# In the last norm GpSimd centres the last eight chunks and VectorE applies the scale and shift of the last two

**Profiler page.** The page is one execution under the profiler, slowest core; times in us unless marked ns, Lnnn a source line. Parts: engine busy times, 40 slices in busy tenths (PEclk is TensorE's granted clock), DMA queues, the critical chain, the costliest instruction groups (busy, mean ns, idle before and its releaser), DMA issues.

```text
span 1549.7 us, 36648 instructions
## 1 busy us (share of the span) xinstructions
PE 1506.0 (97%) x15464; PEld 1458.8 (94%) x15464; DVE 913.9 (59%) x1217; ACT 647.7 (42%) x769; POOL 89.8 (6%) x126
## 2 busy tenths in 40 slices
PE   7999999999999999999999999999999999999996
PEld 7999898889889999987999999999999999999995
DVE  4444646458743467763886666666666544444566
ACT  5344343434525444554544344543333333333434
POOL 0000000002244001001000000000000000000000
PEclk9999999999999999999999999999999999999998
DMA  8799789795679967547545554556766655555453
GB/s 303 277 372 342 286 297 362 275 392 203 254 271 343 342 246 260 201 167 264 195 163 181 171 188 165 190 178 215 271 230 244 217 184 172 188 181 176 161 180 117
DMA packets 72528, 365.11 MB, mean 236 GB/s; under 512 B 9073, under 2 KB 10426, under 8 KB 45658
## 3 DMA queue, kind: packets, MB, share of 16 engines
q1 hardware_dynamic: 56962, 310.00, 56.0%
q0 software_dynamic: 13664, 52.31, 9.1%
q10 hardware_dynamic: 1792, 1.20, 0.4%
HBM read 353.20 MB, written 10.47 MB: 235 GB/s over the span
## 4 chain that ended last, share of the span: by engine, by line
PE 87%; DVE 5%; DMA 3%; ACT 2%; issue 2%; SPq 1%; ACTq 0%; DVEq 0%
PE psum_g L556 24%; PE psum_g L557 24%; PE psum_g L558 23%; PE M L2265 4%; DVE wl L540 2%; PE M L2421 1%; ACT wh L535 1%; PE M L556 1%; PE M L557 1%; PE M L558 1%; PE psum_g L2627 1%; PE M L2280 1%; PE M L2290 1%; DMA chain<-state_dn_t 1%; DMA pj<-x_t 1%
## 5 line engine op out<-in xcount | busy, mean ns | idle before, releaser
L556 PE MATMUL psum_g<-xh,wh 128*128 128x264 f32 (+1 forms) x2382 | 695.0, 292 | 5.9 <-issue 2.3
L558 PE MATMUL psum_g<-xh,wl 128*128 128x264 f32 (+1 forms) x2382 | 677.6, 284 | 1.6 <-issue 1.6
L557 PE MATMUL psum_g<-xl,wh 128*128 128x264 f32 (+1 forms) x2382 | 678.2, 285 | 0.0
L540 DVE TENSOR_TENSOR wl<-raw,wh 128x2048 fp32r<-128x2048 f32 (+1 forms) x205 | 461.7, 2252 | 288.6 <-ACT wh L535 287.9
L535 ACT CAST wh<-raw 128x2048 fp32r<-128x2048 f32 (+1 forms) x221 | 414.7, 1876 | 243.2 <-PE psum_g L558 194.6
L556 PEld LDWEIGHTS psum_g<-xh,wh 128*128 128x128 f32 x2382 | 450.9, 189 | 17.6 <-issue 12.5
L557 PEld LDWEIGHTS psum_g<-xl,wh 128*128 128x128 f32 x2382 | 451.3, 189 | 5.2 <-issue 4.9
L558 PEld LDWEIGHTS psum_g<-xh,wl 128*128 128x128 f32 x2382 | 449.6, 189 | 0.0
L556 PE MATMUL psum_g<-gh,wh 128*128 128x264 f32 x704 | 200.4, 285 | 0.4 <-DVE wl L540 0.4
L557 PE MATMUL psum_g<-gl,wh 128*128 128x264 f32 x704 | 199.4, 283 | 0.0
L558 PE MATMUL psum_g<-gh,wl 128*128 128x264 f32 x704 | 199.4, 283 | 0.0
(11 more groups left out here) (475 smaller groups left out, 1696.6 us busy)
## 6 DMA issues: line engine op xcount, KB each, us to landing
raw<-w_t SPq DMA_DIRECT2D x88, 1024.0 KB, 4.9
raw<-w_in_t SPq DMA_DIRECT2D x53, 1024.0 KB, 7.1
kring<-cache_k_t SPq DMA_DIRECT2D x96, 512.0 KB, 6.0
sraw<-cache_k_t SPq DMA_DIRECT2D x32, 512.0 KB, 7.1
raw<-w_out_t SPq DMA_DIRECT2D x16, 1024.0 KB, 5.6
raw<-w2a_t SPq DMA_DIRECT2D x16, 1024.0 KB, 4.9
raw<-w2b_t SPq DMA_DIRECT2D x16, 1024.0 KB, 4.9
raw<-w2c_t SPq DMA_DIRECT2D x16, 768.0 KB, 4.2
```

Of the source, the lines that this page charges most:

```text
L540: eng.tensor_tensor(wl[:, u % 2, 0:nk], raw[:, u % 2, 0:nk], wh[:, u % 2, 0:nk].bitcast(F32), ALU.subtract).then_inc(raw_used, 1)
L556: nc.tensor.matmul(out, hi_w, x_hi(k), start=(k == order[0]), stop=False)
L557: nc.tensor.matmul(out, hi_w, x_lo(k), start=False, stop=False)
L558: last = nc.tensor.matmul(out, lo_w, x_hi(k), start=False, stop=(k == order[-1]))
```

**Timings so far.**

| what | us |
|---|---|
| median of three runs | 1549.36 |
| profiled execution | 1551.47 |
| its span in the trace | 1549.7 |
| TensorE matmuls busy | 1506.0 |
| VectorE busy | 913.9 |
| ScalarE busy | 647.7 |
| GpSimd busy | 89.8 |

**Task.**

```python
def layer_norm(x, g, b):
    xf = x.astype(jnp.float32)
    mu = xf.mean(-1, keepdims=True)
    var = jnp.square(xf - mu).mean(-1, keepdims=True)
    return ((xf - mu) * lax.rsqrt(var + LN_EPS) * g.astype(jnp.float32) + b.astype(jnp.float32)).astype(x.dtype)

def post_norm(x, sub, g, b):
    return layer_norm(ALPHA * x + sub, g, b)
...
        xp = post_norm(xp, swiglu(xp, ffn_w1[l], ffn_w2[l]), ln_g[l, 2], ln_b[l, 2])
        xs = post_norm(xs, swiglu(xs, ffn_w1[l], ffn_w2[l]), ln_g[l, 2], ln_b[l, 2])
```

**Modification.** GpSimd (`pool`) waits for the mean and for the last square and then centres groups 3, 4 and 5 in place. VectorE centres and scales groups 0 to 2 as before, waits for GpSimd at groups 3 to 5 and scales them, and then applies `g` and `b` to the two chunks of group 5 itself; ScalarE leaves that group out. The store of group 5 waits for a semaphore of its own. The steps of VectorE's semaphore are counted on by two in place of one.

```diff
--- before.py
+++ after.py
@@ -453,6 +453,8 @@
         l_act = steps("l_act", ["log", "rstd"] + [f"{n}{g}" for g in range(NG) for n in "ah"])
         l_dve = steps("l_dve", ["mean", "msq", "var", "vmax", "c0", "c1", "n0", "n1", "c2", "n2", "c3", "n3", "c4", "n4", "c5", "n5"])
         l_lo = steps("l_lo", [f"lo{g}" for g in range(NG)])
+        l_pool = steps("l_pool", ["c3", "c4", "c5"])
+        y_last = sem("y_last")
         xk_full, xv_full = sem("xk_full"), [sem(f"xv_full{g}") for g in range(2)]
         m_act, m_dve = (steps(f"m_{e}", [f"{n}{g}" for g in range(PARTS)]) for e, n in (("act", "h"), ("dve", "l")))
         x_pool = steps("x_pool", ["zero"])
@@ -774,7 +776,10 @@
                     for u in range(4):
                         load_unit(sp, i + turn, u, w_tile(a[s2_ + "_t"], i * 4 + u), nk)
             for g, part in enumerate(LN_PARTS):
-                sp.wait_ge(y_ready, g + 1)
+                if g < NG - 1:
+                    sp.wait_ge(y_ready, g + 1)
+                else:
+                    sp.wait_ge(y_last, 1)
                 sp.dma_start(o["y"][:, part], xf[:, part]).then_inc(y_out, 16)
             sp.wait_ge(y_out, 16 * NG)
             sp.wait_ge(conv_kept, 16)
@@ -887,6 +892,13 @@
                 if b + 2 < NSAMP:
                     pool.wait_ge(h_out[s], 16 * (b // 2 + 1))
                     load_state(b + 2)
+
+            wait(pool, l_dve, "mean", 1)
+            pool.wait_ge(sq_made, SQUARES[3])
+            for g in range(3, NG):
+                x = xf[:, LN_PARTS[g]]
+                nc.gpsimd.tensor_tensor(x, x, mean[:].unsqueeze(1).to_broadcast([P, x.shape[1], T]),
+                                        ALU.subtract).then_inc(l_pool.sem, 1)
 
 
         @block.scalar
@@ -1187,6 +1199,8 @@
                 for g, part in enumerate(LN_PARTS):
                     if g in before:
                         before[g]()
+                    if i == 2 and g == NG - 1:
+                        continue
                     wait(act, l_dve, f"n{g}", r)
                     for k in range(part.start, part.stop):
                         ins = nc.scalar.activation(xf[:, k], xf[:, k], ACT.Identity, bias=ln_gb[:, 1, i, k:k + 1],
@@ -1919,9 +1933,18 @@
                     low(4)
                     low(5)
                 else:
-                    for g in range(2, NG):
-                        centre(g)
-                        scale(g)
+                    centre(2)
+                    scale(2)
+                    for g in range(3, NG):
+                        wait(dve, l_pool, f"c{g}")
+                        x = xf[:, LN_PARTS[g]]
+                        nc.vector.tensor_tensor(x, x, rstd[:].unsqueeze(1).to_broadcast([P, x.shape[1], T]),
+                                                ALU.mult).then_inc(l_dve.sem, 2)
+                    wait(dve, l_dve, f"n{NG - 1}", ROUND[i])
+                    for k in range(LN_PARTS[-1].start, LN_PARTS[-1].stop):
+                        last = nc.vector.tensor_scalar(xf[:, k], xf[:, k], ln_gb[:, 0, i, k:k + 1], ln_gb[:, 1, i, k:k + 1],
+                                                       ALU.mult, ALU.add)
+                    last.then_inc(y_last, 1)
 
 
             wait(dve, f_dve, "lo1")
```

**Effect.** About level: a run takes 0.30% more time than it did.

| | before | after |
|---|---|---|
| median of 20 runs, us | 1546.15 | 1551.16 |
| lowest to highest, us | 1542.28 to 1551.38 | 1548.21 to 1553.76 |
| span of the profiled execution, us | 1549.7 | 1549.0 |

After to before is 1.0030, with a 95% interval of 1.0022 to 1.0038: slower by 4.6 us (3.4 to 5.9) by this ratio, clear of the noise; the two medians differ by 5.0 us. The three runs that stand ahead of the prediction are among the 20 of before, and their median lies 3.2 us above that of all 20.

The account below looks back on a forecast made before the run. In the last norm VectorE sets when ScalarE's last eight chunks start, and ScalarE the end. ScalarE ending 1.4 us earlier, less 0.5 us for the stores, gains 0.9 us of 1549: 1548.4 us, range 1545.4 to 1551.4.

Parts of the forecast that it names:

- GpSimd centres behind VectorE's back, in 4.5 us: Last norm: GpSimd's three centrings take an estimated 4.5 us, about 1534.4 to 1538.9, while VectorE does its own work.
- GpSimd could take twice as long and still not hold up ScalarE: Last norm: GpSimd's centrings, estimated at 4.5 us, could last twice that without delaying ScalarE.
- With group 2 scaled, ScalarE runs ten chunks without a wait and ends 1.4 us earlier: Last norm: ScalarE starts group 2 at 1540.59, runs ten chunks at 0.51 us, ends near 1545.7, 1.4 us earlier.
- The last two stores leave together, since SyncE sends them in order, and that costs 0.5 us: End of kernel: SyncE sends group 5 only behind group 4, so both stores leave together; estimated 0.5 us off the gain.
- VectorE applies scale and shift to the last two chunks at 0.30 us each: Last norm: VectorE's own two chunks, priced by its 0.30 us tensor_scalar, end near 1543.8.
- The way to end slower: the two hinder each other at SBUF; if all of GpSimd's 4.5 us were added to VectorE's line, ScalarE ends 3.1 us later: Last norm: VectorE and GpSimd hinder each other at SBUF; ScalarE 3.1 us later, about 1553 us in all; slower: chance 0.04.

**Why the prediction was wrong.**

The prediction forecast 0.9 us less and a kernel within 0.3%; measured was 1.0030 times the time before, 4.6 us (3.4 to 5.9) more, at the edge of what the forecast called within 0.3%. That the measured median of 1551.16 us lies inside the stated range of 1545.4 to 1551.4 is luck: the base of 1549.36 us, the median of three runs, lay 3.2 us above that of all 20, and this took up more than half of the 5.9 us by which the medians came out worse than forecast (5.0 more instead of 0.9 less). In what follows, the last norm is the time from VectorE's instruction that makes the mean to the end of the span.

**The main cause: GpSimd's subtractions lock VectorE out.** While a GpSimd tensor_tensor that reads SBUF was under way, VectorE's instructions on SBUF with two inputs, and its fast tensor_scalar (0.30 us, where that of the mean, of the same shape and out of PSUM, takes 0.43), did not get done until it had ended. VectorE's tensor_scalar on `rstd` took 1.92 us instead of 0.30 and its first two centrings 3.52 us instead of 1.32: 3.82 us on the path to the end. With the same three subtractions put beside the old kernel, on a tile that nobody reads, the last norm grew by 3.77 us and the kernel took 1.0028 times the time (1.0014 to 1.0042). The Trainium skill's page "SBUF — State Buffer", section "Who interferes with whom", says that VectorE and GpSimd share a pair of SBUF ports by an exclusive lock for a whole instruction, that a VectorE instruction with two SBUF inputs contends with a GpSimd instruction that reads SBUF and not with one that only writes, and that VectorE's two-port forms, of which tensor_scalar has one, contend with GpSimd without that limit. The traces agree, if the tensor_scalar of 0.30 us is taken for such a form: with three memsets in place of the subtractions VectorE's two centrings took 1.31 us, with subtractions 3.52 us, and the tensor_scalar was held up in both (2.89 and 1.92 us). It isn't that both engines read the tile of the mean: the tensor_scalar doesn't touch it.

Point by point:

- *GpSimd centres behind VectorE's back, in 4.5 us.* The overlap is the step that failed. The work was not hidden: of the 5.67 us that GpSimd was busy, 3.82 us came back as time of VectorE. The size was about right: without GpSimd's own waits for VectorE, its three subtractions come to an estimated 4.57 us, 2.1 to 2.2 ns an element (each counted from the end of the VectorE instruction that was under way to its own end), and a row of 512 elements had given 2.1.
- *GpSimd could take twice as long and still not hold up ScalarE.* Beside the point, and no run tests it. VectorE never waited for GpSimd's results: its scalings of the last three groups ran 1.25, 0.70 and 0.70 us, back to back. VectorE was held up all the same when nobody needed the result, by 3.77 us with the subtractions on the unread tile.
- *With group 2 scaled, ScalarE runs ten chunks without a wait and ends 1.4 us earlier.* Right in itself: from VectorE's first scaling to ScalarE's last end it took 8.90 us instead of 10.37, a gain of 1.47 us. It came after a loss of 3.82 us.
- *The last two stores leave together, since SyncE sends them in order, and that costs 0.5 us.* The mechanism was right, the term was half its size: 0.99 us, of which 0.49 is the later issue (0.85 us behind ScalarE's end instead of 0.36) and 0.5 the later landing (2.7 us instead of 2.2). With VectorE's own two chunks alone and no GpSimd, ScalarE ended 0.99 us earlier and the last norm was still 15.75 us against 15.78, so this half of the change gains nothing.
- *VectorE applies scale and shift to the last two chunks at 0.30 us each.* They took 0.41 us each, 0.74 together, and ended at 1543.51, two microseconds ahead of ScalarE; it made no difference.
- *The way to end slower: the two hinder each other at SBUF; if all of GpSimd's 4.5 us were added to VectorE's line, ScalarE ends 3.1 us later.* That is what happened, with 3.82 us added and ScalarE 2.36 us later (15.58 us behind the mean's start instead of 13.22). The whole side of a loss over 0.3% was given a chance of 0.04, and the prediction did not look whether the two engines had met earlier in the trace of before. They had.

The row from which the forecast took GpSimd's rate (1.08 us for 128x512) stands for four instructions, and around three of them the timeline of the kernel before shows the lockout; this is one (start us, us, engine, line, operation):

```profile
392.70 1.15 POOL L814 TENSOR_TENSOR chain<-C,g_hc 128x512 f32<-128x512 f32 x1 [4.71 <-DVE pj L1590]
...
392.86 1.27 DVE L1468 TENSOR_TENSOR pj<-kv 128x256 f32<-128x256 f32 x1
```

GpSimd's tensor_tensor runs from 392.70 to 393.85, and VectorE's, with two inputs in SBUF and no tile in common with it, starts within it, takes 1.27 us and ends at 394.13. At 226.00 and 311.60 us a scalar_tensor_tensor of VectorE with both inputs in SBUF meets GpSimd in the same way. What these two lines of VectorE take otherwise is told by all their instructions (duration ns min/median/max, first and last start us):

```profile
L1468 DVE TENSOR_TENSOR pj<-kv x8: 417/418/1266, 115.3 to 392.9; 128x256 f32<-128x256 f32 x8
L1458 DVE SCALAR_TENSOR_TENSOR kv<-pj,conv_w,kv x72: 481/483/1142, 74.1 to 364.5; 128x255 f32<-128x255 f32 x24, 128x254 f32<-128x254 f32 x24, 128x253 f32<-128x253 f32 x24
```

Seven of the eight lie near 418 ns, the one beside GpSimd took 1266; of the 72, the two beside GpSimd took 1142 ns and the others near 483. Looking up not only GpSimd's duration, but also what became of VectorE meanwhile, could have turned the forecast.

The sum over the last norm, 3.82 - 1.47 + 0.99 = 3.34 us, stands beside 4.6 us (3.4 to 5.9) in the timings. What is between them isn't settled; for the run with the subtractions aside the trace gave 3.77 us and the timing 4.3 (2.2 to 6.5), and for GpSimd's centring alone 3.30 and 2.9 (0.8 to 5.0), so the timings do not show a cost outside the norm each time.

**What to carry to other kernels.**

An idle GpSimd is not free help for VectorE: before elementwise work is moved to it, look at what VectorE runs meanwhile. Where that was tensor_tensor on two SBUF tiles or a fast tensor_scalar, the two took turns by whole instructions here, and GpSimd is the slower of the two (an estimated 2.1 to 2.2 ns an element against VectorE's 1.2): the path lost 3.82 us to it and had 1.47 us back. Whether they get in each other's way could be read from the trace of before, in the maximum of a VectorE line whose median is much shorter. When the end of a kernel is a row of stores in a fixed order, look at the turn of the last one: here the last group was done 1.9 us earlier than the one ahead of it, and its store still waited its turn and landed later. And a single span says little of a change of some microseconds, if the runs ahead of the change differ by more; count from an instruction close to it.

**What the runs showed of the hardware that was not expected.**

- A VectorE instruction that waited for GpSimd was not sure here of its turn when the GpSimd instruction ended. With three memsets in a row the tensor_scalar waited 2.89 us, through the first and the second; between two subtractions it came in after the first (1.92 us).
- GpSimd is held up too: of its two subtractions of the same shape one took 1343 ns and the other 1754 ns, while VectorE's first centring ran; from the end of the VectorE instruction under way to their own end both took 1.15 us.
- VectorE's scalar_tensor_tensor with one input in PSUM took 0.43 us within GpSimd's first subtraction, the same as without it; one with both inputs in SBUF took 1142 ns instead of 483 beside a GpSimd tensor_tensor.
- The start of the last norm moved between 1529.72 and 1536.62 us in the six profiled executions, though nothing ahead of it was changed: 6.9 us, more than any effect measured here.
